# Sliding attention's probability transposes and value product one inverse round later; first expert's weight rows loaded region by region

### What does this kernel compute?

```python
for l in range(DEPTH):                      # DEPTH = 2
    h = rmsnorm(x, attn_norm[l])
    proj = h @ w_in[l]
    pa, pb, pc, pd = jnp.split(proj, [A_COLS, A_COLS + B_COLS, A_COLS + B_COLS + C_COLS], axis=-1)
    ...
    oa = swa_sink_attention(qa, ka, va.reshape(b_, s_, SWA_KV_HEADS, HEAD_DIM), swa_sinks[l])
    oa = rmsnorm(oa, swa_out_norm[l]).reshape(b_, s_, GROUP_WIDTH)
    ...
    mix = jnp.concatenate([oa, ob, oc, od], axis=-1).astype(x.dtype)
    x = x + mix @ w_out[l]
    h = rmsnorm(x, ffn_norm[l])
    if l % 2 == 0:
        x = x + swiglu(h, ffn_w1[l // 2], ffn_w3[l // 2], ffn_w2[l // 2])
    else:
        x = x + moe_swiglu(h, router[l // 2], moe_w1[l // 2], moe_w3[l // 2], moe_w2[l // 2])

def swa_sink_attention(q, k, v, sinks):
    ...
    p = jnp.exp(scores - m)
    w = p / (p.sum(axis=-1, keepdims=True) + jnp.exp(sink - m))
    o = jnp.einsum('bnhgqj,bnjhd->bnqhgd', w, vw)

def moe_swiglu(h, router, w1, w3, w2):
    ...
    for e in range(N_EXPERTS):              # 8 experts, w1 and w3 1024 x 1408, w2 1408 x 1024
        out = out + combine[..., e:e + 1].astype(h.dtype) * swiglu(h, w1[e], w3[e], w2[e])
    return out
```

### What does the change do?

Two parts. In both layers the transposes of group A's probabilities (PT0, PT1 and PT2 with their evacuations on ScalarE) move from round 7 to round 8, the product with the values (AO) from round 8 to round 9, and the division by the denominators on VectorE from behind round 8 to behind round 9, just ahead of the head norm that was there already. And the loads of the first expert's rows, so far in the order of the rows, each behind the release of ring slots or, from row 9 on, behind the residual update (`x_updated`), are now in the order in which the parts of the arena come free: each waits for the last user of its own region only. What is computed is the same, and so are the instructions on the four compute engines.

```diff
--- before.py
+++ after.py
@@ -211,9 +211,9 @@
 
 
 FILLERS = {1: (("KDT", 1), ("GAT", 0)), 2: (("KVE", 1), ("KVO", 0)), 3: (("QT", 1), ("KT", 0)),
-           4: (("S0", 1), ("S10", 0)), 5: (("GO", 0),), 6: (("RH0", 1),), 7: (("PT0", 0), ("PT1", 1)), 8: (("AO", 1),)}
-
-MIDDLE = {4: ("S11", 1), 7: ("PT2", 0)}
+           4: (("S0", 1), ("S10", 0)), 5: (("GO", 0),), 6: (("RH0", 1),), 8: (("PT0", 0), ("PT1", 1)), 9: (("AO", 1),)}
+
+MIDDLE = {4: ("S11", 1), 8: ("PT2", 0)}
 
 
 ROUNDS = (("N2",), ("N4", "T2"), ("N8", "T3"), ("T4",), ("Xa", "Tr"), ("Ta",), ("Xb",), ("Tb",), ("Xc",), ("Tc",))
@@ -517,16 +517,41 @@
                 src = t_in["moe_w2"][0, e].rearrange("(c p) n -> p c n", p=P)[:, 2 * b:2 * b + m, :]
                 sp.dma_start(rows_b[:, 2 * b:2 * b + m, :], src).then_inc(b_landed[b], 16)
 
-            for k in range(ROWS_A):
-                first, last = k * D_FFE // SLOT, ((k + 1) * D_FFE - 1) // SLOT
-                if last < SLOTS:
-                    for r in range(first, last + 1):
-                        wait_released(max(n for n in range(FIRST_MOE) if slot(n) == r))
-                else:
-                    sp.wait_ge(sem("x_updated"), 2 * NT * (2 * (DEPTH - 1) + 1))
+            last_layer = DEPTH - 1
+
+            def wait_slots(*used):
+                for r in used:
+                    wait_released(max(n for n in range(FIRST_MOE) if slot(n) == r))
+
+            wait_slots(5)
+            expert_row_a(0, 8)
+            wait_slots(0)
+            expert_row_a(0, 0)
+            sp.wait_ge(sem("window_done"), DEPTH)
+            expert_rows_b(0, 3)
+            expert_rows_b(0, 4)
+            wait_slots(1)
+            expert_row_a(0, 1)
+            expert_row_a(0, 2)
+            wait_full(sp, "U1", last_layer)
+            expert_row_a(0, 15)
+            wait_full(sp, "Y1", last_layer)
+            for k in range(9, 15):
                 expert_row_a(0, k)
-            for b in range(ROWS_B):
-                expert_rows_b(0, b)
+            wait_slots(2)
+            expert_row_a(0, 3)
+            expert_rows_b(0, 0)
+            expert_rows_b(0, 1)
+            wait_slots(3)
+            expert_row_a(0, 4)
+            expert_row_a(0, 5)
+            wait_slots(4)
+            expert_row_a(0, 6)
+            expert_row_a(0, 7)
+            sp.wait_ge(sem("mix_ready"), DEPTH)
+            expert_rows_b(0, 2)
+            sp.wait_ge(sem("x_updated"), 2 * NT * (2 * (DEPTH - 1) + 1))
+            expert_rows_b(0, 5)
             sp.wait_ge(sem("passes_ready"), 1)
             n = sp.value_load(passes_i[0:1, 0:1], min_val=1, max_val=MAX_PASSES)
             with sp.Fori(0, n * N_EXPERTS - 1) as i:
@@ -762,9 +787,9 @@
                 grams(l, 1)
                 project_tokens("P12", l, n0 + 11, GW)
 
-                steps = {1: b_scores, 2: b_states, 3: a_transpose, 4: a_scores, 5: b_output, 6: first_rows, 7: a_probs,
-                         8: a_output}
-                middle = {4: a_score, 7: a_prob}
+                steps = {1: b_scores, 2: b_states, 3: a_transpose, 4: a_scores, 5: b_output, 6: first_rows, 8: a_probs,
+                         9: a_output}
+                middle = {4: a_score, 8: a_prob}
                 for r in range(len(ROUNDS)):
                     if r in steps:
                         steps[r](l)
@@ -1405,7 +1430,7 @@
                         evacuate("KDT", l, b_kdt, both(bank("KDT", l)[:, 0:256]))
                     elif r == 6:
                         right_hand_side(0)
-                    elif r == 7:
+                    elif r == 8:
                         for i in range(3):
                             probs_out(i)
                     for c in range(NT):
@@ -1829,7 +1854,7 @@
                 dve.wait_ge(sem("stick_done"), l + 1)
                 before = {2: b_states, 4: window_sums}
                 middle = {4: window_sum}
-                after = {1: b_masks, 4: window_masks, 6: b_output, 8: window_output, 9: window_norm}
+                after = {1: b_masks, 4: window_masks, 6: b_output, 9: window_end}
                 for r in range(len(ROUNDS)):
                     if r in before:
                         before[r](l)
@@ -1952,6 +1977,10 @@
                               ALU.mult)
                 frees(last, "AO", l)
                 wait_evacuated(dve, "AO", l)
+
+            def window_end(l):
+                window_output(l)
+                window_norm(l)
 
             def window_norm(l):
                 head_norm(normed[:, 0, :], row("swa"), tok[:, :, 0:GW]).then_inc(sem("window_done"), 1)
```

### What did one profiled run look like?

How to read it: one execution, slowest core, us unless ns; L and a number is a source line. 1 busy time by engine, 2 the same in 40 slices (tenths; PEclk the granted TensorE clock), 3 DMA queues, 4 the chain that set the end, 5 groups by cost and what they waited for, 6 DMA issues and landing times.

```text
span 987.2 us, 24509 instructions
## 1 busy us (share of the span) xinstructions
PE 968.5 (98%) x11036; PEld 750.3 (76%) x11036; DVE 258.9 (26%) x614; ACT 175.2 (18%) x377; POOL 71.3 (7%) x89
## 2 busy tenths in 40 slices
PE   9999999999999999999999999999999999999996
PEld 7887875688888744488877748869697786969692
DVE  3414763300000000123537535030202212130304
ACT  3354150200000000121542412010101000010101
POOL 2000601000000000000024100000000000000000
PEclk9999999999999999999999999999999999999998
DMA  9843202344455344434410049999999999999971
GB/s 312 259 134 122 87 3 85 126 142 127 158 171 170 133 168 167 149 110 152 147 45 32 2 147 350 397 414 384 399 401 400 400 399 402 386 416 387 411 297 42
DMA packets 90097, 222.93 MB, mean 226 GB/s; under 512 B 6080, under 2 KB 53952, under 8 KB 89920
## 3 DMA queue, kind: packets, MB, share of 16 engines
q1 hardware_dynamic: 86528, 212.29, 58.2%
q0 software_dynamic: 1680, 5.90, 2.5%
q10 hardware_dynamic: 1840, 4.00, 1.1%
HBM read 215.89 MB, written 6.29 MB: 225 GB/s over the span
## 4 chain that ended last, share of the span: by engine, by line
PE 95%; ACT 2%; DVE 1%; issue 1%; DMA 0%; POOL 0%; DVEq 0%; POOLq 0%; ACTq 0%
PE bank L559 93%; PE bank L570 1%; PE bank L1156 1%; DMA x_sb<-in_x 0%; ACT hT L1300 0%; ACT arena L1445 0%; PE bank L938 0%; ACT arena L1442 0%; ACT arena L1305 0%; POOL small L1528 0%; PE bank L906 0%; ACT tok L1288 0%; DVE arena L1870 0%; ACT hT L1305 0%; PE bank L709 0%
## 5 line engine op out<-in xcount | busy, mean ns | idle before, releaser
L559 PE MATMUL bank<-arena 128*64 128x96 f32 (+6 forms) x8612 | 513.7, 277 | 4.7 <-issue 2.5
L559 PEld LDWEIGHTS bank<-arena 128*64 128x64 f32 (+4 forms) x8612 | 384.6, 136 | 132.4 <-issue 110.5
L559 PE MATMUL bank<-hT,arena 128*128 128x256 f32 (+1 forms) x1196 | 254.8, 380 | 1.3 <-ACT hT L1300 1.3
L559 PEld LDWEIGHTS bank<-hT,arena 128*128 128x128 f32 (+1 forms) x1196 | 220.2, 187 | 34.4 <-issue 4.2
L559 PE MATMUL bank<-arena,hT 128*128 128x256 f32 (+3 forms) x556 | 135.3, 405 | 1.6 <-ACT hT L1305 1.3
L559 PEld LDWEIGHTS bank<-arena,hT 128*128 128x128 f32 (+2 forms) x556 | 88.8, 181 | 38.4 <-issue 26.5
L1638 DVE TENSOR_TENSOR arena<-arena,bank 128x256 f32<-128x256 f32 (+3 forms) x66 | 32.1, 489 | 256.0 <-ACT arena L1472 143.0
L1305 ACT COPY arena<-bank 128x512 f32<-128x512 f32 (+2 forms) x62 | 30.5, 495 | 119.0 <-PE bank L559 116.8
L1528 POOL TENSOR_TENSOR small<-small 128x1 f32<-128x1 f32 (+1 forms) x18 | 18.7, 1038 | 391.2 <-DVE small L1655 299.5
L1498 ACT ACTIVATE arena<-bank 128x480 f32<-128x480 f32 x16 | 9.1, 571 | 203.0 <-PE bank L559 203.0
L1638 DVE TENSOR_TENSOR arena<-arena 128x512 f32<-128x512 f32 (+2 forms) x50 | 32.1, 665 | 26.9 <-ACT arena L1305 26.3
(11 more groups left out here) (190 smaller groups left out, 431.1 us busy)
## 6 DMA issues: line engine op xcount, KB each, us to landing
arena<-in_moe_w SPq DMA_DIRECT2D x128, 704.0 KB, 19.8
arena<-in_moe_w SPq DMA_DIRECT2D x40, 1024.0 KB, 20.8
arena<-in_ffn_w SPq DMA_DIRECT2D x33, 1024.0 KB, 5.5
arena<-in_w_in SPq DMA_DIRECT2D x22, 1024.0 KB, 5.4
arena<-in_w_out SPq DMA_DIRECT2D x8, 1024.0 KB, 5.0
arena<-in_moe_w SPq DMA_DIRECT2D x8, 512.0 KB, 20.7
arena<-in_w_in SPq DMA_DIRECT2D x2, 1088.0 KB, 6.0
consts<-in_consts SPq DMA_DIRECT2D x1, 1330.5 KB, 6.1
```

The source lines that it names most:

```text
L559: return nc.tensor.matmul(o, lhsT, rhs, start=start, stop=stop, skip_group_check=True)
```

### How fast was the old version?

| what | value |
|---|---|
| time, median of 3 (lowest to highest) | 991.32 us (990.2 to 992.11) |
| the profiled execution: its time, its span | 989.01 us, 987.2 us |
| PE, DVE, ACT, POOL busy, share of the span | 98%, 26%, 18%, 7% |
| granted TensorE clock, mean | 0.997 |
| DMA rate at 550 to 560, 560 to 570, 570 to 580, 580 to 590, 590 to 600 us | 2, 35, 120, 190, 211 GB/s |
| DMA rate at 600 to 610, 610 to 620, 720 to 800, 800 to 900 us | 416, 378, 401, 397 GB/s |
| DMA rate at 945 to 950, 950 to 960, 960 to 970 us | 414, 254, 0 GB/s |
| loads of the first expert's rows: first 16 issued, last 6 issued | 524.5 to 598.7 us, 598.8 to 617.1 us |

### What did the forecast say?

The prediction took TensorE to bound the kernel nearly everywhere. From 991.3 us it took 4.1 us off for the first expert's weights and added 1.4 us for the moved work: 988.6 us, range 986.6 to 990.6.

### Did it help?

New time over old: 1.0016, so close to no change.

Over 20 runs each the changed kernel took 992.28 us in the median (990.28 to 995.74) and the kernel before 990.92 us (989.19 to 992.74), a ratio of 1.0016 with a 95% interval of 1.0009 to 1.0023: about 1.6 us slower. Forecast were 988.6 us and a gain of 2.7 us.

The account below looks back on a forecast made before the run.

Parts of the forecast that it names:

- the first expert waits about 4.2 us for its weights: First pass of the expert loop: about 4.2 us is waiting for weights; loads asked for earlier take 4.1 us off.
- The cost of the moved work: Group A's work moved in each layer: the last Tc comes about 0.7 us later, +1.4 us over two layers.
- TensorE idle 0.8 us ahead of the products Xc: Round 8: TensorE reaches Xc at about 551.8 us, but VectorE's subtractions start at 551.97 only; about 0.8 us idle.
- ScalarE evacuates PT2: Ahead of Xc's evacuation: ScalarE must evacuate PT2 first, and the value product (1.62 us) stands between this and Tc.
- The end of the last round (Tc): End of the rounds: the last Tc, at 555.76 us before, comes about 0.7 us later.
- The prediction's way to the other side: Group A shift costs 2 us per layer, late first rows leave 2 us won: about 993.4 us; chance of slower 0.04.
- the earlier start of the other transfers buys nothing: Expert loop: transfers other than the first expert's, started earlier, gain nothing, as TensorE sets the 44.91 us period.

### Why was the prediction wrong?

**The main cause: moving sliding attention's transposes and value product one inverse round later costs 1.5 us of TensorE's time in each of the two layers, and the new order of the loads gives back less than that.** With the move alone the kernel took 993.75 us against 990.93, ratio 1.0023 (1.0012 to 1.0034); with the loads alone the ratio was 0.9983 in one comparison and 0.9999 in another. Both together measured 1.0016. The transposes of sliding attention's output ahead of the output projection (M0), the point by which both kernels have done the same work, come 1.57 us later in layer 0 and 3.07 us later in layer 1; neither trace has a fall of the clock between its first microseconds and these points.

**The step that failed: that the first expert waits about 4.2 us for its weights, and that the change takes 4.1 us off.** It was a subtraction: the first pass of the expert loop took 39.1 us to its transposes, a later one 34.7 us for the same products, and the difference was called waiting for weights. (39.1 - 34.7 is 4.4, not 4.2; by start times the same products take 34.6 us in the next pass, 660.49 to 695.09.) It isn't. In the changed kernel all 17.3 MB are asked for by 598.6 us and the queues run empty at 610 us, yet the first pass takes 38.5 us. With all of the first expert's rows asked for only behind 594 us, nine of them (6.5 MB) later than before, it takes 38.9 us. The rows of before could have told it: its last row of w1 and w3 is asked for at 598.7 us, and lands at 616.2 us, while the last pair is used only some 26 us or more after the loop's start at 611 us. The last w2 rows are asked for at 611.9 us, take 26.9 us and so are there by 639 us, ahead of the narrow products, which start at 644.5 us. And the gaps of that pass are named "issue" in the profile; where the weights were really late, in the kernel with all its first loads late, the profile says "DMA arena<-in_moe_w", ahead of the narrow products.

**What the extra time of the first pass is.** It is 39.1 - 34.6 = 4.5 us in the kernel before. Of these, 0.46 us are four two-column products ahead of the loop itself, which the measure took in. Gaps named "issue" make 2.5 us, 2.2 us in the changed kernel. They lie between groups of 126 to 128 records of matmuls, and only in the first pass. Matmul ends are modelled, so such a gap shows less than the time lost: set beside the next pass record by record, the first pass of the kernel before falls back by 0.22, 0.53, 0.59, 1.69 and 0.38 us, 3.4 us in all, at five places 126 to 128 records apart. The last 0.65 us are spread and were not traced to anything. The trace has seven instruction transfers there, in both kernels. The instruction queue's row of the DMA queues (packets, MB, share), the kernel before, 611 to 655 us:

```profile
q8 instruction: 7, 0.11, 1.0%
```

That is 16 KB each, some 6 us apart, as often as 128 matmul and 128 weight load records go by, and the loop's later passes have none. Each of the gaps listed ends 1.3 to 1.5 us behind the end of such a transfer (those of 625.4, 631.4, 638.2 and 644.5 us, each 1.0 to 1.2 us long). So the first pass fetches the code that the others find in place. The Trainium skill, page "Runtime: NRT & Kernel Launch", section "Instruction fetch mechanics", says that instructions are refilled in 16 KiB blocks of 256 over the sequencer's own DMA queue and calls the cost "mostly hidden"; the trace agrees on the size and the spacing, but here up to 1.5 us at a block show, in another trace 2.06 us. Why the fetch comes late stays open. With the new order of the loads and the second expert's rows asked for three pairs later, so that the DMA engines were nearly idle from 620 to 625 us (share 0.18), TensorE did the first 624 records without a gap and 1.3 us faster than in the kernel before. That fits a fetch that is slowed by weights on the same engines. But it is one trace, two blocks ended without a gap in it while the share was 0.90 to 1.02 (625 to 635 us), and the next gap was 2.06 us: contention is a possible reason for part of the gaps, not a shown one.

**The cost of the moved work: the foreseen waits came, but it was put at half its size, and one wait was missed.** Forecast was 0.7 us in each layer, 1.4 us in all; the traces show 1.5 us in each, 3.07 us in all. The prediction had TensorE idle 0.8 us ahead of the products Xc (round 8), for VectorE's subtractions behind the head norm; it is 1.00 us. That ScalarE evacuates PT2, the last of the moved transposes, ahead of Xc came true (555.59, then 556.20 us), and the value product also waits 0.27 us for it. The end of the last round (Tc) was put 0.7 us later and is 1.1 us later in each layer. Missed altogether was a bank: the second block of transposes ahead of the output projection (M2) goes into the bank that held the value product, and VectorE now divides, and so frees it, behind Tc's evacuations; TensorE waits 0.50 us for it in each layer and comes out 0.39 us later. With the division put back ahead of Tc's evacuations that wait and the 0.39 us are gone in both layers. The prediction's way to the other side named VectorE's late head norm and priced the move at 2 us in each layer; the norm was the right place, but it also left out the bank.

**What the earlier loads bought.** The prediction said that the earlier start of the other transfers buys nothing, as TensorE sets the period. In all traces with the old or the new order the period of the loop is 44.91 us, so in the traced executions this holds. Only when all of the first expert's rows were asked for late did the transfers set it, at 45.2 to 45.3 us.

**The clock is scatter, not the change.** In the changed kernel's trace the loop starts 1.5 us later because the granted clock fell to 1.2 GHz for 3.4 us ahead of it, behind a wait of 1.05 us for the norm and the router's 2 us of eight-column products. One trace of the unchanged kernel and one of two with only the loads reordered have the same fall in the same place. The Trainium skill, "TensorE: Matmul & The Clock Gate", section "Part 1: The HAM clock gate", says that the clock is set by how busy TensorE has been recently; the falls here agree, as all lie behind waits or in stretches of small products, though the same waits pass without a fall in other traces. With the work moved alone, the two falls lay at the end of the rounds, behind the new waits of 1.16 and 1.00 us; but the changed kernel had none there in its trace, and the unchanged one and the one with reordered loads each had one there in another trace. The move doesn't make falls clearly more frequent: the granted clock, averaged over all timed executions, is 0.9966 in the changed kernel (20) and 0.9962 with the work moved alone (8), against 0.9965 in the kernel before (30), and one fall of 3.4 us takes off 0.0017.

**The sum as measured.** Moved work: medians 2.8 us apart, 2.3 us by the ratio, 3.1 us in the trace. Loads: between 0 and -1.7 us. Together 1.1 to 2.8 us, and 1.6 us was measured, where the forecast was 1.4 - 4.1 = -2.7 us. The measured size of the loads' part, and how it would come about, stays open: neither a wait that they remove nor a shorter period is in the traces, the two comparisons of one and the same kernel differ (0.9983 and 0.9999), and the kernel before against itself measured 1.0006 (0.9998 to 1.0015). A comparison here is good to about 0.1%, and the part is between nothing and 0.17%.

### What carries over to other kernels?

Before a longer first pass of a loop is put down to late data, set the landing time of each transfer beside its first use, and read the releaser's name: "issue" is not a transfer, and a loop's first pass also fetches its code. When work is moved by one step of a rotation, follow its PSUM bank as well: the next user of the bank waits for the evacuation, and that moved too. Filler work between dependent rounds pays where the wait is; put behind it, the wait comes back and the filler is added to the chain.

### What did the runs show of the hardware?

Ahead of the last microseconds of the span, falls of the granted clock to 1.2 GHz lasted 3.4 us each and came at different places from execution to execution of one and the same kernel: ahead of the loop, at the end of the rounds or nowhere (four traces of the unchanged kernel: none, one ahead of the loop, none, one at the end of the rounds). One cost 1.5 us of a span of 987 us ahead of the loop. The first pass of a loop with some 1,700 records of matmuls and weight loads took 38.3 to 40.2 us to its transposes in these four traces, where the same products take 34.6 us in the next pass, and all later periods agree to 0.01 us; this scatter is about as large as what one fall of the clock costs. And the transfers, at their limit, need 45.2 us for one expert's 17.3 MB with the tokens' traffic, only 0.3 us more than TensorE's work: the two are nearly balanced, and a lead gained early is not worn away by more than that in a pass.
